# The end of a ConvGLU layer: the order of gates, additions and final scalings on VectorE, and five tiles scaled by ScalarE and GpSimd

## The chip, the cores and the metric

The kernel runs on 8 cores of one Trainium2 chip. Each core takes one element of the batch (2048 latent tokens of width 1024, 256 context tokens) through the whole layer; the cores exchange nothing. A core has five engines with a queue each, which they work off in order: TensorE (PE, matrix products), VectorE (DVE), ScalarE (ACT), GpSimd (POOL) and SyncE (SP, which issues transfers). They meet only at semaphores. The metric is the device time in microseconds (us) of the slowest core; lower is better. The median of the runs before is 1005.04 us, from 3 runs between 1002.82 and 1007.72.

## The reference

Per layer the reference normalises and modulates the tokens, mixes them with two groups of heads (mLSTM and windowed attention), adds the result, and then runs a channel mixer (ConvGLU) and a last norm. The change touches the end of the last two:

```python
def conv_glu(h, w_up, conv_w, conv_b, w_down):
    a, val = jnp.split(h @ w_up, 2, axis=-1)
    a = jax.nn.gelu(dwconv(a, conv_w, conv_b))
    return (a * val) @ w_down
...
    x = x + g_f * conv_glu(modulate(rmsnorm(x, norm_ffn[l]), sh_f, sc_f),
                           w_up[l], ffn_conv_w[l], ffn_conv_b[l], w_down[l])
...
return rmsnorm(x, final_norm)
```

`h` is 2048 x 1024, `w_up` 1024 x 5632, `w_down` 2816 x 1024; the convolution runs over three neighbouring tokens, channel by channel. The last norm divides each token by the root of its mean square and multiplies by the vector `final_norm`.

## The kernel before, in words

**Up pieces.** The 2816 hidden channels lie in 22 blocks of 128 (called c here), the tokens in 5 groups of 410 (g). `up_piece` makes one block for one group: eight matmuls give the gate half in a PSUM bank (L720, "an up block" in what follows), ScalarE applies the centre tap of the convolution and the bias (L1679), eight more matmuls give the value half, VectorE adds the two neighbouring taps (L1690, L1694), ScalarE applies the GELU (L1699), and VectorE multiplies with the value half and writes the gated product in bf16 (L1701, "the gate"). The product goes into a buffer that was once called qT or kT, and these are its names in a profile. Four generators work off the list of pieces side by side.

**Down blocks.** The 22 channel blocks form four groups, of 6, 6, 5 and 5. When a group is gated, `down_tile` goes through the 16 token tiles T of 128 rows; for each of two halves of 512 columns, `down_half` issues 6 or 5 matmuls into one bank (L1738, "a down block") and VectorE adds the bank to the residual stream (L1743, tile `x1_T`). The weights `wdb` come by a transfer on GpSimd's queue and are first multiplied by the modulation gate on GpSimd (L1638).

**Final tiles.** With the fourth group a tile is complete, and `fin_tile` takes it: ScalarE squares it and sums each row (L574), GpSimd makes the inverse root of the sum in two small instructions on one column (L578, L579), VectorE multiplies the tile by that column and by the norm vector `fnb` in one instruction (L1757, "the scaling"), and SyncE issues the transfer of the result (512 KB a tile). Two lanes, `fin_lane(0)` and `fin_lane(1)`, take the even and the odd tiles.

**What sets the order.** Nothing is ordered on the chip beyond the queues: a planner in the kernel's build writes each queue's order down once. Every lane of work is a generator that yields a request (an engine, what it needs, a rank) before it records its instructions. The planner (`KB.run`, `KB.start_of`) keeps an estimated time for each engine, takes for each engine the candidate that can start now with the lowest sum of lane rank and request rank, or, where none can, the one with the lowest estimated start plus ranks, and of the engines' candidates the one that starts first. Up lanes have the rank 0.5, the down lane -0.1, the final lanes -0.2. What a lane records between two yields stands in the queues at once: in `down_half` the addition was recorded together with the matmuls of its block, without a request of its own.

Of the kernel before, what the change touches and what calls it, by code (L numbers as in the profile page):

```python
# [9 lines left out]
AF = mybir.ActivationFunctionType  # L10
# [403 lines left out]
def build():  # L414
# [1297 lines left out]
    def down_tile(gi, T):  # L1712
        c0_, c1_ = GROUPS[gi]
        gs = range(T * 128 // GW, (T * 128 + 127) // GW + 1)
        last = gi == len(GROUPS) - 1
        b = None
        for half in range(2):
            yield Req("pe", [GK(gt_of[c], g) for c in range(c0_, c1_) if c in gt_of for g in gs], banks=1, slack=1.5,
                      when=lambda: all((c, g) in g_done for c in range(c0_, c1_) for g in gs) and all(c in wdb_of for c in range(c0_, c1_)))
            down_half(gi, T, half, gs)  # L1720
        d_done.add((gi, T))
        if T == NT - 1:
            for c in range(c0_, c1_):
                R_wdb.give(wdb_of[c])
                R_gT.give(gt_of[c])
        if last:
            tail.append(fin_tile(T))

    def down_half(gi, T, half, gs):
# [5 lines left out]
        def mm(e):  # L1735
            ins = None
            for i, c in enumerate(range(c0_, c1_)):
# [2 lines left out]
            return ins  # L1740
        kb.op("pe", mm, reads=[GK(k, g) for k in gk for g in gs] + ws, writes=[PS(b)], dur=t_pe(512, c1_ - c0_))
        xs = x1[T][:, half * 512:(half + 1) * 512]
        kb.op("dve", lambda e: e.tensor_tensor(xs, ps1(b), xs, ALU.add),  # L1743
              reads=[PS(b), ("x1_%d" % T, half)], writes=[("x1_%d" % T, half)], dur=t_dve(512))
        kb.give(b)
# [3 lines left out]
    def fin_tile(T):  # L1749
        si = NTT + NT + T  # L1750
        X1K = [("x1_%d" % T, 0), ("x1_%d" % T, 1)]
        yield Req("act", X1K)
        rms_ops(x1[T][:], X1K, si, sqf[:], "sqf")
        yield Req("pool", [("stat0", si)])
        rstd_op(si)
        yield Req("dve", [("stat1", si), "fnb"])
        kb.op("dve", lambda e: e.scalar_tensor_tensor(x1[T][:], x1[T][:], stat[:, 1, si:si + 1], fnb[:], ALU.mult, ALU.mult),  # L1757
              reads=X1K + [("stat1", si), "fnb"], writes=X1K, dur=1.28)
        yield Req("sp", X1K)
        kb.dma("sp", out_v[T], x1[T][:], reads=X1K, kbytes=512, final=True)  # L1760

# [16 lines left out]
    for i in range(2):  # L1778
        st.append((0.5, late_lane(up_lane)))
    st.append((-0.1, down_lane()))  # L1780
    st.append((-0.2, fin_lane(0)))
    st.append((-0.2, fin_lane(1)))
    kb.run(st)
    kb.wait_all("sp", kb.end_tokens)
    return kb.build()
# [101 lines left out]
```

How the kernel before makes its waits and increments, by code:

```python
            def emit(e, lst):  # L348
                for (waits, fn, inc) in lst:
                    for (k, v) in waits:
                        e.wait_ge(sems[k], v)
                    if fn is None:
                        continue
                    ins = fn(e)
                    ins.then_inc(sems[inc[0]], inc[1])
```

## Time and profile before

| what | value |
|---|---|
| median of the runs (3) | 1005.04 us |
| profiled execution, device time | 1002.84 us |
| span on its slowest core (core 5) | 1001.3 us |
| spans of the other cores | 989.1 to 996.4 us |
| busy share of the span: PE, DVE, ACT, POOL | 83%, 64%, 45%, 34% |
| TensorE between 600 and 977 us | never idle for long: 376.7 of 377 us busy |

The span counts from the first to the last instruction of one core; the device time of the same execution is 1.5 us longer. The table's shares are averages over the whole program. The stage that the change touches begins at 603 us with the first down block and goes to the end, and in the chain of waits (the path followed back from the last instruction) it consists of TensorE's two matmul lines alone until 970 us. A busy share of 64% on VectorE therefore says little by itself: what counts is when it is asked for something that TensorE or the end waits for.

### The profile page before, as it was taken

The numbers are of one execution on the slowest core, as the hardware profiler recorded it, in microseconds if no ns is written. First come the engines' busy times: TensorE is split into PE (matmuls) and PEld (weight loads), VectorE is DVE, ScalarE is ACT, GpSimd is POOL, SyncE is SP. The second block draws the span as 40 slices with busy tenths as digits, with TensorE's granted clock in tenths as the row PEclk, the third lists the DMA queues.
The fourth block names the chain that finished last, engine by engine and source line by source line (L and its number), as shares of the span: only waits on it lengthen the run. The fifth ranks groups of instructions, "written<-read, shape, count | busy, mean of one in ns | idle before, by whom it ended". The sixth has DMA issues, their size and how long they took to land.

```text
span 1001.3 us, 18479 instructions; the slowest of 8 cores (989.1 to 1001.3 us)
## 1 busy us (share of the span) xinstructions
PE 829.3 (83%) x5658; PEld 453.2 (45%) x5658; DVE 640.4 (64%) x1241; ACT 450.1 (45%) x779; POOL 343.6 (34%) x430
## 2 busy tenths in 40 slices
PE   0163699887789976567979999999999999999994
PEld 0132355544344434344544554455544555455551
DVE  0041478778877767577876765566655666667776
ACT  0365644464545556577886441134411343124442
POOL 2142477555221138576652540112201123011111
PEclk9996799989799997799999999999999999999998
DMA  9989969850000037522222941122311232001122
GB/s 145 213 203 193 145 73 139 97 93 11 6 12 12 18 53 103 78 80 75 81 75 58 175 81 30 22 43 48 53 28 22 38 64 47 0 12 64 63 106 105
DMA packets 65166, 74.29 MB, mean 74 GB/s; under 512 B 32176, under 2 KB 48560, under 8 KB 64688
## 3 DMA queue, kind: packets, MB, share of 16 engines
q0 software_dynamic: 27008, 37.79, 26.0%
q1 hardware_dynamic: 38064, 35.32, 14.0%
q8 instruction: 50, 0.82, 0.3%
q14 instruction: 44, 0.36, 0.1%
HBM read 95.60 MB, written 8.39 MB: 104 GB/s over the span
## 4 chain that ended last, share of the span: by engine, by line
PE 64%; DMA 13%; DVE 7%; issue 6%; ACT 4%; POOL 4%; SPq 1%; DVEq 0%; POOLq 0%; ACTq 0%
PE pp L720 42%; PE pp L1738 15%; DMA xbuf<-x 4%; DMA wada<-w_ada 3%; PE pp L1264 2%; DMA adst<-w_ada 2%; PE pp L1235 2%; DMA ymT<-ytm 1%; POOL vwb L1129 1%; DVE Cst L1149 1%; PE pp L645 1%; PE pp L1142 1%; SPq L210 1%; DMA xbuf<-ctx 1%; ACT pT L1240 1%
## 5 line engine op out<-in xcount | busy, mean ns | idle before, releaser
L720 PE MATMUL pp<-hxT,wub 128*128 128x410 bf16 (+3 forms) x1760 | 311.2, 337 | 0.6 <-ACT ytm L1491 0.6
L720 PEld LDWEIGHTS pp<-hxT,wub 128*128 128x128 bf16 x1760 | 171.3, 98 | 136.3 <-issue 1.9
L1679 ACT ACTIVATE fac<-pp,ffcw 128x410 f32<-128x410 f32 (+1 forms) x110 | 76.3, 694 | 151.0 <-PE pp L720 150.9
L1743 DVE TENSOR_TENSOR x<-pp,x 128x512 f32<-128x512 f32 x128 | 88.6, 692 | 84.6 <-PE pp L1738 84.6
L1699 ACT ACTIVATE fac<-fac 128x410 f32<-128x410 f32 (+1 forms) x110 | 59.9, 545 | 126.3 <-DVE fac L1694 126.1
L1738 PE MATMUL pp<-wdb,qT 128*128 128x512 bf16 x384 | 105.0, 383 | 4.8 <-DVE kT L1701 4.6
L1240 ACT ACTIVATE pT<-pp 128x1024 bf16<-128x1024 f32 x78 | 77.0, 1028 | 44.8 <-PE pp L1235 44.3
L1738 PE MATMUL pp<-wdb,kT 128*128 128x512 bf16 x320 | 90.4, 381 | 0.1
L1690 DVE SCALAR_TENSOR_TENSOR fac<-pp,ffcw,fac 128x410 f32<-128x410 f32 (+2 forms) x110 | 70.4, 640 | 26.2 <-ACT fac L1679 24.2
L1694 DVE SCALAR_TENSOR_TENSOR fac<-pp,ffcw,fac 128x410 f32<-128x410 f32 (+1 forms) x110 | 70.9, 644 | 11.8 <-DVE fac L1690 0.5
L578 POOL TENSOR_SCALAR stat<-stat 128x1 f32<-128x1 f32 x50 | 13.5, 270 | 176.2 <-ACT sqf L574 85.2
L210 POOL DMA_DIRECT2D wub<-w_up x22 | 12.3, 562 | 164.2 <-PE pp L720 164.2
L720 PE MATMUL pp<-hxT,wq 128*128 128x414 bf16 (+2 forms) x320 | 66.2, 359 | 0.8 <-DVE rt L734 0.5
L1738 PEld LDWEIGHTS pp<-wdb,qT 128*128 128x128 bf16 x384 | 37.6, 98 | 50.4 <-issue 6.6
L1638 POOL TENSOR_TENSOR wdb<-wdb,gfbc 128x1024 bf16<-128x1024 bf16 x22 | 47.1, 2154 | 28.9 <-DMA wdb<-w_down 28.8
L667 DVE TENSOR_SCALAR hxT<-pp,scsh 128x256 bf16<-128x256 bf16 (+1 forms) x73 | 27.9, 433 | 44.3 <-ACT hxT L664 41.8
L645 PE MATMUL pp<-identb,xnb 128*128 128x128 bf16 x144 | 15.1, 279 | 41.4 <-ACT xnb L618 32.7
L1738 PEld LDWEIGHTS pp<-wdb,kT 128*128 128x128 bf16 x320 | 31.4, 98 | 38.0 <-issue 1.5
L901 ACT ACTIVATE acc<-pp,qkcw 128x410 f32<-128x410 f32 (+2 forms) x44 | 29.9, 683 | 39.3 <-PE pp L720 31.8
L574 ACT ACTIVATE xnb<-xbuf 128x1024 bf16<-128x1024 f32 x18 | 19.0, 1055 | 60.5 <-DMA xbuf<-x 57.2
L1701 DVE TENSOR_TENSOR qT<-fac,pp 128x410 bf16<-128x410 f32 (+1 forms) x60 | 34.3, 576 | 17.4 <-PE pp L720 10.7
L1129 POOL TENSOR_TENSOR vwb<-v,gd 128x516 bf16<-128x516 bf16 x15 | 16.7, 1111 | 80.8 <-DVE v L1083 70.3
(169 smaller groups left out, 1435.8 us busy)
## 6 DMA issues: line engine op xcount, KB each, us to landing
wub<-w_up POOLq DMA_DIRECT2D x22, 512.0 KB, 5.3
xbuf<-x SPq DMA_DIRECT2D x16, 512.0 KB, 10.0
adst<-w_ada POOLq DMA_DIRECT2D x16, 512.0 KB, 8.4
x<-x SPq DMA_DIRECT2D x16, 512.0 KB, 3.7
out<-x SPq DMA_DIRECT2D x16, 512.0 KB, 2.7
wdb<-w_down POOLq DMA_DIRECT2D x22, 256.0 KB, 6.1
wada<-w_ada POOLq DMA_DIRECT2D x8, 512.0 KB, 17.4
wq<-w_qk POOLq DMA_DIRECT2D x8, 256.0 KB, 11.7
```

Source lines behind the costliest of these rows:

```text
L667: kb.op("dve", lambda e, c=c, src=src, d_=d_: e.tensor_scalar(d_, src, scsh[:, sc_i, c:c + 1], scsh[:, sh_i, c:c + 1], ALU.mult, ALU.add), ...
L720: ins = e.matmul(ps1(b)[:, c0:c0 + n], lhs(k), rhs(k), start=(k == 0), stop=(k == KC - 1))
L901: kb.op("act", lambda e: e.activation(ac[:, 0:m], ps1(b)[:, o0 - i0:o1 - i0], AF.Identity, bias=qkcw[:, j, 3:4], scale=qkcw[:, j, 1:2]), r ...
L1240: kb.op("act", lambda e: e.activation(bufof[pk][:].rearrange("p a c -> p (a c)"), ps2(b), AF.Exp, scale=0.125), reads=[PS(b), PS(b + 1)], ...
L1638: kb.op("pool", lambda e: e.tensor_tensor(wd[:], wd[:], gfbc[:], ALU.mult), reads=[w] + GF, writes=[w], dur=2.2)
L1679: kb.op("act", lambda e: e.activation(ac[:, 0:m], ps1(ba)[:, o0 - i0:o1 - i0], AF.Identity, bias=ffcw[:, c, 3:4], scale=ffcw[:, c, 1:2]), ...
L1690: kb.op("dve", lambda e: e.scalar_tensor_tensor(ac[:, s:m], ps1(ba)[:, o0 - i0 - 1 + s:o1 - i0 - 1], ffcw[:, c, 0:1], ac[:, s:m], ALU.mult ...
L1694: kb.op("dve", lambda e: e.scalar_tensor_tensor(ac[:, 0:m - s2], ps1(ba)[:, o0 - i0 + 1:o1 - i0 + 1 - s2], ffcw[:, c, 2:3], ac[:, 0:m - s2 ...
L1699: kb.op("act", lambda e: e.activation(ac[:, 0:m], ac[:, 0:m], AF.Gelu_apprx_tanh), reads=[ak], writes=[ak], dur=t_act(m, 0, False))
L1701: kb.op("dve", lambda e: e.tensor_tensor(gt[:, o0:o1], ac[:, 0:m], ps1(bv)[:, 0:m], ALU.mult), reads=[ak, PS(bv)], writes=[GK(gk, g)], dur ...
L1738: ins = e.matmul(ps1(b), bufof[gk[i]][:, T * 128:(T + 1) * 128], bufof[ws[i]][:, half * 512:(half + 1) * 512], start=(i == 0), stop=(c == ...
L1743: kb.op("dve", lambda e: e.tensor_tensor(xs, ps1(b), xs, ALU.add), reads=[PS(b), ("x1_%d" % T, half)], writes=[("x1_%d" % T, half)], dur=t ...
```

## The change

The addition of a down block now yields a request of its own to VectorE before it is recorded, with a rank of 0.3 on top of the lane's -0.1; so `down_half` has become a generator. The final lanes' rank rises from -0.2 to 0.3. And of the final tiles the odd ones below 11 (T = 1, 3, 5, 7 and 9: five, where the change's title says four) are no longer scaled by VectorE in one instruction: ScalarE multiplies the tile by the column of inverse roots (L1759 of the changed kernel), and GpSimd multiplies the result by `fnb` (L1762, "the product").

```diff
--- before.py
+++ after.py
@@ -1717,7 +1717,7 @@
         for half in range(2):
             yield Req("pe", [GK(gt_of[c], g) for c in range(c0_, c1_) if c in gt_of for g in gs], banks=1, slack=1.5,
                       when=lambda: all((c, g) in g_done for c in range(c0_, c1_) for g in gs) and all(c in wdb_of for c in range(c0_, c1_)))
-            down_half(gi, T, half, gs)
+            yield from down_half(gi, T, half, gs)
         d_done.add((gi, T))
         if T == NT - 1:
             for c in range(c0_, c1_):
@@ -1740,6 +1740,7 @@
             return ins
         kb.op("pe", mm, reads=[GK(k, g) for k in gk for g in gs] + ws, writes=[PS(b)], dur=t_pe(512, c1_ - c0_))
         xs = x1[T][:, half * 512:(half + 1) * 512]
+        yield Req("dve", [PS(b)], rank=0.3)
         kb.op("dve", lambda e: e.tensor_tensor(xs, ps1(b), xs, ALU.add),
               reads=[PS(b), ("x1_%d" % T, half)], writes=[("x1_%d" % T, half)], dur=t_dve(512))
         kb.give(b)
@@ -1753,9 +1754,16 @@
         rms_ops(x1[T][:], X1K, si, sqf[:], "sqf")
         yield Req("pool", [("stat0", si)])
         rstd_op(si)
-        yield Req("dve", [("stat1", si), "fnb"])
-        kb.op("dve", lambda e: e.scalar_tensor_tensor(x1[T][:], x1[T][:], stat[:, 1, si:si + 1], fnb[:], ALU.mult, ALU.mult),
-              reads=X1K + [("stat1", si), "fnb"], writes=X1K, dur=1.28)
+        if T % 2 and T < NT - 5:
+            yield Req("act", [("stat1", si)])
+            kb.op("act", lambda e: e.activation(x1[T][:], x1[T][:], AF.Copy, scale=stat[:, 1, si:si + 1]),
+                  reads=X1K + [("stat1", si)], writes=X1K, dur=t_act(1024, 1, False))
+            yield Req("pool", X1K + ["fnb"])
+            kb.op("pool", lambda e: e.tensor_tensor(x1[T][:], x1[T][:], fnb[:], ALU.mult), reads=X1K + ["fnb"], writes=X1K, dur=2.2)
+        else:
+            yield Req("dve", [("stat1", si), "fnb"])
+            kb.op("dve", lambda e: e.scalar_tensor_tensor(x1[T][:], x1[T][:], stat[:, 1, si:si + 1], fnb[:], ALU.mult, ALU.mult),
+                  reads=X1K + [("stat1", si), "fnb"], writes=X1K, dur=1.28)
         yield Req("sp", X1K)
         kb.dma("sp", out_v[T], x1[T][:], reads=X1K, kbytes=512, final=True)
 
@@ -1778,8 +1786,8 @@
     for i in range(2):
         st.append((0.5, late_lane(up_lane)))
     st.append((-0.1, down_lane()))
-    st.append((-0.2, fin_lane(0)))
-    st.append((-0.2, fin_lane(1)))
+    st.append((0.3, fin_lane(0)))
+    st.append((0.3, fin_lane(1)))
     kb.run(st)
     kb.wait_all("sp", kb.end_tokens)
     return kb.build()
```

The changed code's lines lie 1 to 8 further down: the addition is L1744 there, the scaling L1765. Three places on VectorE's queue show what the planner makes of it. In the rows, `x1_6_243` is the residual tile of T = 6 (the last number is the build's own), `fac` a float32 buffer of an up piece, `pp` one of four pairs of PSUM banks, `stat` the column of inverse roots.

The first place is the last gates before TensorE's last matmuls. Before, on VectorE, from the scaling of tile 9 on:

```order
L1757 SCALAR_TENSOR_TENSOR x1_9_246<-x1_9_246,stat_55,fnb_274 128x1024
L1757 SCALAR_TENSOR_TENSOR x1_10_247<-x1_10_247,stat_55,fnb_274 128x1024
L1757 SCALAR_TENSOR_TENSOR x1_11_248<-x1_11_248,stat_55,fnb_274 128x1024
L1701 TENSOR_TENSOR qT_137<-fac3_265,pp2 128x408
L1690 SCALAR_TENSOR_TENSOR fac4_266<-pp1,ffcw_49,fac4_266 128x408
L1694 SCALAR_TENSOR_TENSOR fac4_266<-pp1,ffcw_49,fac4_266 128x407
L1690 SCALAR_TENSOR_TENSOR fac2_264<-pp0,ffcw_49,fac2_264 128x408
L1694 SCALAR_TENSOR_TENSOR fac2_264<-pp0,ffcw_49,fac2_264 128x407
L1690 SCALAR_TENSOR_TENSOR fac0_262<-pp0,ffcw_49,fac0_262 128x408
L1694 SCALAR_TENSOR_TENSOR fac0_262<-pp0,ffcw_49,fac0_262 128x407
L1701 TENSOR_TENSOR qT_137<-fac4_266,pp1 128x408
L1701 TENSOR_TENSOR kT_140<-fac2_264,pp2 128x408
```

Now, on VectorE, from the last piece's taps on:

```order
L1690 SCALAR_TENSOR_TENSOR fac0_262<-pp1,ffcw_49,fac0_262 128x408
L1694 SCALAR_TENSOR_TENSOR fac0_262<-pp1,ffcw_49,fac0_262 128x407
L1744 TENSOR_TENSOR x1_9_246<-pp3,x1_9_246 128x512
L1765 SCALAR_TENSOR_TENSOR x1_8_245<-x1_8_245,stat_55,fnb_274 128x1024
L1744 TENSOR_TENSOR x1_9_246<-pp3,x1_9_246 128x512
L1744 TENSOR_TENSOR x1_10_247<-pp0,x1_10_247 128x512 x2
L1701 TENSOR_TENSOR kT_140<-fac0_262,pp1 128x408
L1744 TENSOR_TENSOR x1_11_248<-pp2,x1_11_248 128x512 x2
L1765 SCALAR_TENSOR_TENSOR x1_10_247<-x1_10_247,stat_55,fnb_274 128x1024
```

Before, three scalings, six taps and four gates stood between the additions of tiles 9 to 11 and those of tiles 12 to 15; now the last gate stands between additions of tiles 10 and 11, with one scaling (tile 8) and four additions between its taps and itself. On TensorE, six down blocks (tiles 9 to 11) now follow the last up block before the first block of tile 12.

The second place is the end of the queue. Before, on VectorE, the last four additions and the scalings:

```order
L1743 TENSOR_TENSOR x1_14_251<-pp0,x1_14_251 128x512
L1743 TENSOR_TENSOR x1_14_251<-pp1,x1_14_251 128x512
L1743 TENSOR_TENSOR x1_15_252<-pp2,x1_15_252 128x512
L1743 TENSOR_TENSOR x1_15_252<-pp3,x1_15_252 128x512
L1757 SCALAR_TENSOR_TENSOR x1_12_249<-x1_12_249,stat_55,fnb_274 128x1024
L1757 SCALAR_TENSOR_TENSOR x1_13_250<-x1_13_250,stat_55,fnb_274 128x1024
L1757 SCALAR_TENSOR_TENSOR x1_14_251<-x1_14_251,stat_55,fnb_274 128x1024
L1757 SCALAR_TENSOR_TENSOR x1_15_252<-x1_15_252,stat_55,fnb_274 128x1024
```

Now, on VectorE, from the scaling of tile 11 on:

```order
L1765 SCALAR_TENSOR_TENSOR x1_11_248<-x1_11_248,stat_55,fnb_274 128x1024
L1744 TENSOR_TENSOR x1_14_251<-pp0,x1_14_251 128x512
L1744 TENSOR_TENSOR x1_14_251<-pp1,x1_14_251 128x512
L1744 TENSOR_TENSOR x1_15_252<-pp2,x1_15_252 128x512
L1765 SCALAR_TENSOR_TENSOR x1_12_249<-x1_12_249,stat_55,fnb_274 128x1024
L1744 TENSOR_TENSOR x1_15_252<-pp2,x1_15_252 128x512
L1765 SCALAR_TENSOR_TENSOR x1_13_250<-x1_13_250,stat_55,fnb_274 128x1024
L1765 SCALAR_TENSOR_TENSOR x1_14_251<-x1_14_251,stat_55,fnb_274 128x1024
L1765 SCALAR_TENSOR_TENSOR x1_15_252<-x1_15_252,stat_55,fnb_274 128x1024
```

Before, all additions stood ahead of the last four scalings; now the scalings of tiles 11 and 12 stand among the additions, that of tile 12 between the two halves of tile 15.

The third place is the middle of the final tiles. Before, on VectorE, around the scaling of tile 6:

```order
L1743 TENSOR_TENSOR x1_7_244<-pp1,x1_7_244 128x512
L1743 TENSOR_TENSOR x1_7_244<-pp0,x1_7_244 128x512
L1743 TENSOR_TENSOR x1_8_245<-pp2,x1_8_245 128x512
L1743 TENSOR_TENSOR x1_8_245<-pp0,x1_8_245 128x512
L1757 SCALAR_TENSOR_TENSOR x1_6_243<-x1_6_243,stat_55,fnb_274 128x1024
L1757 SCALAR_TENSOR_TENSOR x1_7_244<-x1_7_244,stat_55,fnb_274 128x1024
```

Now, on VectorE, around the same scaling:

```order
L1744 TENSOR_TENSOR x1_6_243<-pp1,x1_6_243 128x512
L1744 TENSOR_TENSOR x1_7_244<-pp2,x1_7_244 128x512
L1765 SCALAR_TENSOR_TENSOR x1_6_243<-x1_6_243,stat_55,fnb_274 128x1024
L1690 SCALAR_TENSOR_TENSOR fac4_266<-pp1,ffcw_49,fac4_266 128x408
L1694 SCALAR_TENSOR_TENSOR fac4_266<-pp1,ffcw_49,fac4_266 128x407
L1744 TENSOR_TENSOR x1_7_244<-pp3,x1_7_244 128x512
```

Before, the additions of three tiles ran together and the scalings followed them; now the scaling of an even tile stands between the two additions of the next odd tile, with two taps behind it, and the odd tile's own scaling has left the queue. On GpSimd's queue the two small instructions of tiles 6 and 7 now stand between the product of tile 5 and that of tile 7, and the pattern is the same for 1, 3, 5 and 7; the product of tile 9 stands behind the inverse root of tile 10. Before, GpSimd had only the inverse roots there. On SyncE's queue only the transfers of tiles 9 and 10 change places.

## Rows read from the trace of the kernel before

**Rows 1.** the page's first line: span of the profiled core, and of all cores

```profile
span 1001.3 us, 18479 instructions; the slowest of 8 cores (989.1 to 1001.3 us)
```

**Rows 2.** windows from stretch to stretch: us, busy time by engine, clock, DMA share, GB/s

```profile
600.00:700.00 100.00, 100.00 (x530) 51.61 (x529) 60.05 (x96) 25.39 (x43) 13.02 (x12) 1.00 0.21 34
...
900.00:977.00 77.00, 77.00 (x416) 40.35 (x413) 60.51 (x89) 34.98 (x59) 11.04 (x24) 1.00 0.20 79
...
977.00:981.60 4.60, 0.00 (x0) 0.01 (x1) 4.16 (x8) 1.63 (x3) 0.00 (x0) 0.98 0.16 64
...
981.60:985.00 3.40, 3.38 (x9) 1.28 (x10) 0.69 (x1) 0.00 (x0) 0.00 (x0) 0.53 0.02 5
...
992.00:1001.30 9.30, 0.00 (x0) 0.00 (x0) 5.56 (x5) 1.15 (x2) 3.19 (x4) 0.66 0.56 226
```

**Rows 3.** the chain that ended last, in order of time: start us, us, what

```profile
886.82 11.15 PE pp L720 x64
...
963.61 6.49 PE pp L1738 x30
...
981.62 10.37 PE pp L1738 x40
```

**Rows 4.** VectorE's timeline around TensorE's stop: start us, us, engine, line, operation, tiles

```profile
970.80 2.47 DVE L1757 SCALAR_TENSOR_TENSOR x<-x,stat,fnb 128x1024 f32<-128x1024 f32 x2
...
974.24 1.28 DVE L1757 SCALAR_TENSOR_TENSOR x<-x,stat,fnb 128x1024 f32<-128x1024 f32 x1 [0.97 <-POOL stat L579]
...
975.45 0.57 DVE L1701 TENSOR_TENSOR qT<-fac,pp 128x408 bf16<-128x408 f32 x1
...
975.93 0.64 DVE L1690 SCALAR_TENSOR_TENSOR fac<-pp,ffcw,fac 128x408 f32<-128x408 f32 x1
...
976.67 0.64 DVE L1694 SCALAR_TENSOR_TENSOR fac<-pp,ffcw,fac 128x407 f32<-128x407 f32 x1
...
980.31 1.06 DVE L1701 TENSOR_TENSOR kT<-fac,pp 128x408 bf16<-128x408 f32 x2
```

**Rows 5.** TensorE's timeline: the first matmuls behind the stop

```profile
981.62 1.44 PE L1738 MATMUL pp<-wdb,qT 128*128 128x512 bf16 x3 [4.62 <-DVE kT L1701]
```

**Rows 6.** VectorE's timeline behind the last matmul

```profile
992.09 0.69 DVE L1743 TENSOR_TENSOR x<-pp,x 128x512 f32<-128x512 f32 x1 [0.39 <-PE pp L1738]
...
992.70 3.67 DVE L1757 SCALAR_TENSOR_TENSOR x<-x,stat,fnb 128x1024 f32<-128x1024 f32 x3
...
996.97 1.28 DVE L1757 SCALAR_TENSOR_TENSOR x<-x,stat,fnb 128x1024 f32<-128x1024 f32 x1 [0.60 <-POOL stat L579]
```

**Rows 7.** ScalarE's timeline behind the last matmul

```profile
992.93 1.06 ACT L574 ACTIVATE sqf<-x 128x1024 bf16<-128x1024 f32 x1 [1.01 <-DVE x L1743]
```

**Rows 8.** GpSimd's timeline: the inverse roots of tile 12 and of tile 15

```profile
987.77 0.22 POOL L578 TENSOR_SCALAR stat<-stat 128x1 f32<-128x1 f32 x1 [13.70 <-ACT sqf L574]
...
988.14 0.57 POOL L579 TENSOR_TENSOR stat<-stat,nhalf 128x1 f32<-128x1 f32 x1
...
994.24 1.01 POOL L578 TENSOR_SCALAR stat<-stat 128x1 f32<-128x1 f32 x1 [1.22 <-ACT sqf L574]
...
995.40 1.39 POOL L579 TENSOR_TENSOR stat<-stat,nhalf 128x1 f32<-128x1 f32 x1
```

**Rows 9.** GpSimd's groups by form: products of two SBUF tiles, xcount, busy us and mean ns

```profile
L1638 POOL TENSOR_TENSOR wdb<-wdb,gfbc 128x1024 bf16<-128x1024 bf16 x22 | 47.1, 2154 | 28.9 <-DMA wdb<-w_down 28.8
...
L1485 POOL TENSOR_TENSOR hsum<-hsum,og 128x512 f32<-128x512 f32 x16 | 18.5, 1155 | 6.9 <-ACT hsq L1477 6.9
```

**Rows 10.** one source line, GpSimd's part: duration ns min/median/max

```profile
L1304 POOL TENSOR_TENSOR wout<-wout,gabc x4: 2127/2597/3080, 360.4 to 388.5; 128x1024 bf16<-128x1024 bf16 x4
```

**Rows 11.** ScalarE's groups by form: scaling a tile by a column

```profile
L1539 ACT ACTIVATE xn<-x,stat 128x1024 bf16<-128x1024 f32 x16 | 18.5, 1153 | 3.0 <-POOL stat L579 3.0
```

**Rows 12.** one source line on VectorE, both inputs in SBUF: duration ns min/median/max

```profile
L929 DVE SCALAR_TENSOR_TENSOR kT<-cth,acc x10: 575/779/1448, 69.8 to 195.4; 128x410 bf16<-128x410 f32 x8, 128x408 bf16<-128x408 f32 x2
```

**Rows 13.** GpSimd's timeline: scaling of the last down-projection weights

```profile
891.27 2.14 POOL L1638 TENSOR_TENSOR wdb<-wdb,gfbc 128x1024 bf16<-128x1024 bf16 x1 [3.31 <-DMA wdb<-w_down]
```


## The prediction, on record before the changed kernel ran

> **What bounds the kernel now.** I first read the spans and the windows. The profiled core ran for 1001.3 us [rows 1]. From the first down blocks to 977 us TensorE has no gap that could be filled: in the rows shown, 100.00 of 100 us and 77.00 of 77 us are busy at full clock [rows 2]. VectorE is busy 60 of those 77 us, ScalarE 35, GpSimd 11. So moving work between those three engines is worth nothing there unless it creates a wait on TensorE; the sum of TensorE's matmuls is the same in both kernels, up blocks of 11.15 / 8 = 1.39 us and last-group down blocks of 6.49 / 6 = 1.08 us [rows 3].
>
> Then I looked for where TensorE is idle. There are two places. From 977.0 to 981.6 us it does nothing [rows 2], and its timeline says for what: 4.62 us, for a gate [rows 5]. VectorE's timeline shows why the gate was late [rows 4]. At 970.80 us two scalings start, and the third waits at the queue's head 0.97 us for its inverse root and ends at 975.5 us. Only then come a gate, three pairs of taps and the last gates; the last of these ends at 981.37 us, and TensorE starts 0.25 us behind it. These are scalings of tiles that nobody waits for, ahead of gates for which TensorE waits. The second place is the tail of 9.30 us behind the last matmul [rows 2]: addition, square, inverse root, scaling, transfer of tile 15.
>
> The stop costs more than its length. The granted clock is 0.53 from 981.6 to 985.0 us and was 1.00 before it [rows 2], that is about 1.2 in place of 2.4 GHz after an idle stretch. The 40 matmuls behind the stop take 10.37 us; at the rate of the blocks before it they would take 40 x 6.49 / 30 = 8.65 us [rows 3]. The difference is 1.72 us.
>
> **The change part by part.** *The stop.* By the new order, TensorE has six down blocks (tiles 9 to 11) between the end of its last up block, which I call U, and the first block that needs the last gate: 6 x 1.08 = 6.48 us. Where is that gate? VectorE gets to it after the scaling of tile 8 and three additions, and that scaling needs an inverse root that GpSimd computes behind the product of tile 7. This is a ring that turns once for two tiles: product, GpSimd's two small instructions for the even tile, VectorE's scaling, two taps, the odd tile's second addition, its square on ScalarE, its inverse root, ScalarE's scaling, the next product. I price it from rows:
> - the product: not in the trace. The nearest are GpSimd's product of two 128x1024 bf16 tiles, 2.15 us, and the float32 one of half the size, 1.155 us, which doubled is 2.31 [rows 9]. Below, 2.13 us is the shortest of four others of 128x1024, and 3.08 the longest [rows 10]. I take 2.15, since size and line match, and keep 2.1 to 3.1.
> - inverse root 0.10 + 0.94 us (987.77 to 988.71) [rows 8]; about 0.18 us from engine to engine, as 996.79 to 996.97 [rows 6, 8];
> - scaling on VectorE 1.21 us from start to start (974.24 to 975.45), taps 0.74 + 0.64 us [rows 4];
> - addition to square 0.84 us, square to inverse root 1.31 us [rows 6, 7, 8], inverse root 0.94 us, handing on 0.18 us;
> - ScalarE's scaling: 1.15 us for the like instruction that writes bf16 [rows 11], handing on 0.18 us. Writing float32 could make it a little longer; I add nothing, and the margin below would bear 0.2.
>
> Sum 2.15 + 1.04 + 0.18 + 1.21 + 1.38 + 0.84 + 1.31 + 0.94 + 0.18 + 1.15 + 0.18 = 10.56 us. TensorE needs for two tiles 4 down and 4 up blocks, 4.32 + 5.56 = 9.88 us. So the ring falls behind by 0.7 us a turn, 2.0 us in the three turns from tile 1 to tile 7. The second block of tile 7 ends four up and two down blocks before U, at U - 7.7; its addition starts 2.0 us late, at about U - 5.6. From there: square, inverse root, ScalarE's scaling (0.84 + 1.31 + 0.94 + 0.18 + 1.15 + 0.18 = 4.6) put the product at U - 1.0; product, tile 8's inverse root and handing on (3.37) put tile 8's scaling at U + 2.4; scaling, three additions of 0.61 (992.09 to 992.70 [rows 6]), the gate's 0.57 [rows 4] and 0.25 to TensorE make U + 6.3. TensorE asks at U + 6.48. The gate is in time by 0.2 us, so I cost it at zero: the stop goes, 4.62 us, and with it the slow matmuls behind it, 1.72 us. Elsewhere the gates have several blocks of lead. What is late next is this same ring.
>
> *ScalarE and GpSimd.* Five scalings by a column (5.8 us) and five products (10.8 us) are added, five scalings of 1.28 us leave VectorE. ScalarE and GpSimd were busy 35 and 11 of 77 us [rows 2]; they carry this, and only its order in the ring costs.
>
> *The tail.* Two effects. The scaling of tile 12 now stands between the halves of tile 15. The first half's addition would start 0.99 us before the end of the last matmul (1.08 earlier than 0.09 us after it), the scaling follows 0.61 us later and lasts 1.21, so the last addition starts at +0.83 us in place of +0.09: 0.74 us lost. If the scaling of tile 11 has left a backlog (two scalings of 1.2 us against the 0.47 us that each of three blocks of 1.08 us leaves beside an addition), another 1.0 us. Against it, the inverse root of tile 15 was held up before: its two instructions took from 994.24 to 996.79 us, 2.55 us, while three scalings ran on VectorE to 996.37; the unhindered pair took 0.94 [rows 6, 8]. Now only two scalings stand behind the last addition. They end 3.1 us after it starts, the root then takes 0.8 us more, and tile 15's scaling can start 4.1 us after that addition in place of 4.88 (992.09 to 996.97): 0.8 us regained. Taken alone that gives -0.1 to +0.9 us. The product of tile 9 adds to it: it stands on GpSimd behind tile 10's root and ahead of those of tiles 11 to 15, and can push these and the scaling of tile 11 by up to 2.1 us. I take +1.1 us, between, with ends -0.1 and +3.0.
>
> *The rest.* On GpSimd's weight queue the last weights' load waits for group three's last down block. In the row their scaling is done at 893.41 us, 6.6 us after that block's end at 886.82, and eight up blocks (to 897.97) lie over it [rows 3, 13]. In the new order seven up blocks, 9.76 us, lie there: 3 us are left, so zero. The added request for each addition delays bank returns; with 8 banks and VectorE at 60 of 77 us busy I cost it at zero, too.
>
> **Sum.** -4.6 - 1.7 + 1.1 = -5.2 us. The profiled execution would go from 1002.84 to 997.6 us; it lies 2.2 us under the median of the runs, and from that median, 1005.04 us, I predict 999.8 us.
>
> **The rivals.**
> *1. The ring is longer than I think.* Each of the products of tiles 1, 3, 5 and 7 lengthens it by the same amount, and past 0.2 us of margin TensorE stands at the last gate. A product of 2.31 us gives 4 x 0.16 - 0.2 = 0.4 us, one of 3.08 us 3.5 us: 1000.2 to 1003.3 us, in the middle 1001.8. For it: the rows' spread [rows 10]. Against it: of that line's four the shortest is at 2.13.
> *2. A collision at tile 9.* The scaling of tile 10 on VectorE and the product of tile 9 on GpSimd are both released at about the same moment (a root on one side, ScalarE's scaling on the other). Two such instructions do hold each other up: GpSimd's small instruction on one column took 1.01 us in place of 0.22 while scalings ran on VectorE [rows 8], and a VectorE instruction with two SBUF inputs took 1.448 us where the shortest took 0.575 [rows 12]. If the product goes first, VectorE stands up to 2.1 us with the additions of tiles 12 to 15 behind it, and the tail takes its upper end: +3.0 in place of +1.1, 1001.7 us. Against it: the blocks leave VectorE 0.47 us each to catch up. The Trainium skill says the same as a rule (SBUF — State Buffer, "SBUF: two separate sides"): VectorE instructions with two SBUF inputs and GpSimd's instructions take a shared pair of ports as an exclusive lock, whoever is first, for the whole instruction. By that rule the collision costs a whole product, or a whole scaling if VectorE is first; the rows agree that one waits for the other.
> *3. Slower than before.* The same ring, if the products are held up so far that TensorE waits longer at the last gates than it did: break-even at (5.2 + 0.2) / 4 = 1.35 us more, a product of 3.5 us, and at 4.8 us the time is 0.5% above the median, 1010 us. Nothing in the rows is that long; the longest product is 3.08 us.
> *4. It doesn't show.* The wait of 4.6 us goes, but comes back elsewhere, as in the weights' 3 us of cover or in TensorE's waits for banks, and the tail takes the rest: 1004 us.
>
> **How the numbers follow.** Forecast 0.52 (own range 997 to 1002), ring 0.18 (1001.8), collision 0.14 (1001.7), no effect 0.09 (1004), slower 0.07. A change under 0.5% (5.0 us) can't be told from none with this kernel. The forecast lies just beyond this bound; runs of one kernel spread by 4.9 us, and their medians by less. I give faster by over 0.5% 0.49: seven tenths of the forecast's 0.52, and four in ten of the two rivals with a small price (0.36 + 0.13). Slower by over 0.5% gets 0.06, nearly all of the slower rival. The rest, 0.45, is within. The range reaches from 995.5 (no cost in the tail, and a low median) to 1005 us, taking in all but the slower rival.
>
> **What would show it.** Right: TensorE busy without a gap from 600 us to its last matmul, the clock at 1.00 to the end, the last matmul 5 to 6.5 us earlier, the tail between 9.2 and 12.3 us; the products near 2.15 us. Wrong: an idle stretch on TensorE before tile 12's first block with a gate as its cause (the ring), products over 2.5 us, a scaling on VectorE of over 2 us (collision), a wait for a bank or for weights, or a tail of over 13 us.

## The result and the profile after

In the first comparison (six runs of each kernel) the kernel before had a median of 1002.67 us (1001.11 to 1007.72) and the changed one 996.47 us (995.61 to 999.42): a ratio of 0.9924, 95% interval 0.9897 to 0.9951. A second comparison, with more runs, stands below: 0.9953 (0.9933 to 0.9973). The change makes the kernel faster by about half a per cent; the forecast was 999.8 us, 5.2 us under the median that was known then. In some executions, of either kernel, one half of the chip shows a lower granted clock and takes several per cent longer; all medians here leave these out.

The profiled run of the changed kernel took 995.61 us. The page's first line, which answers to [rows 1]:

```profile
span 994.1 us, 18515 instructions; the slowest of 8 cores (983.7 to 994.1 us)
```

The windows after, with the columns of [rows 2]:

```profile
600.00:700.00 100.00, 100.00 (x531) 51.67 (x530) 59.59 (x96) 24.73 (x41) 12.87 (x12) 1.00 0.20 35
...
900.00:970.00 70.00, 69.94 (x372) 36.08 (x371) 48.02 (x75) 32.51 (x53) 19.30 (x24) 1.00 0.16 59
970.00:976.00 6.00, 6.00 (x29) 2.60 (x28) 5.04 (x8) 3.84 (x6) 1.81 (x5) 1.00 0.41 162
976.00:984.00 8.00, 6.65 (x31) 2.84 (x29) 8.00 (x9) 2.90 (x6) 5.56 (x6) 1.00 0.36 145
984.00:994.10 10.10, 0.00 (x0) 0.00 (x0) 6.05 (x6) 2.30 (x4) 3.13 (x5) 0.60 0.62 249
```

TensorE is busy to 982.65 us without a stop, and the granted clock is 1.00 to there; the window of before in which TensorE was busy for 0.00 us, and the one at a clock of 0.53, are gone. The chain of waits shows the same, one piece where [rows 3] had two with the stop between them:

```profile
967.52 15.15 PE pp L1738 x70
```

Seventy matmuls take 15.15 us, 0.216 us each; before, the last forty alone took 10.37 us, 0.26 us each. Now the place where the stop was. VectorE's timeline after (start us, us, engine, line, operation), which answers to [rows 4 and 6]:

```profile
970.04 1.28 DVE L1765 SCALAR_TENSOR_TENSOR x<-x,stat,fnb 128x1024 f32<-128x1024 f32 x1 [0.29 <-POOL stat L579]
971.24 1.88 DVE L1744 TENSOR_TENSOR x<-pp,x 128x512 f32<-128x512 f32 x3
973.04 0.57 DVE L1701 TENSOR_TENSOR kT<-fac,pp 128x408 bf16<-128x408 f32 x1
...
975.73 3.47 DVE L1765 SCALAR_TENSOR_TENSOR x<-x,stat,fnb 128x1024 f32<-128x1024 f32 x1 [0.93 <-ACT x L1759]
979.12 2.47 DVE L1744 TENSOR_TENSOR x<-pp,x 128x512 f32<-128x512 f32 x4
...
985.70 0.68 DVE L1744 TENSOR_TENSOR x<-pp,x 128x512 f32<-128x512 f32 x1
986.30 2.46 DVE L1765 SCALAR_TENSOR_TENSOR x<-x,stat,fnb 128x1024 f32<-128x1024 f32 x2
989.73 1.28 DVE L1765 SCALAR_TENSOR_TENSOR x<-x,stat,fnb 128x1024 f32<-128x1024 f32 x1 [0.97 <-POOL stat L579]
```

TensorE's timeline after: the last two matmuls of tile 11, the first block that needs the last gate, and the last matmuls. It answers to [rows 5]:

```profile
973.40 0.59 PE L1738 MATMUL pp<-wdb,kT 128*128 128x512 bf16 x2
973.86 0.81 PE L1738 MATMUL pp<-wdb,qT 128*128 128x512 bf16 x3
...
982.05 0.59 PE L1738 MATMUL pp<-wdb,kT 128*128 128x512 bf16 x2
```

The last gate ends at 973.61 us and TensorE goes on at 973.86, the 0.25 us later that it took before, too. There is no bracket of idle time, but nothing was to spare: two matmuls from 973.40 on, 0.216 us apart, put the block at 973.83, so it began 0.03 us late. Behind it one scaling, that of tile 10, takes 3.47 us in place of 1.28. GpSimd's timeline after shows what ran beside it:

```profile
935.11 2.38 POOL L1762 TENSOR_TENSOR x<-x,fnb 128x1024 f32<-128x1024 f32 x1 [1.68 <-DVE fac L1694]
...
944.86 2.36 POOL L1762 TENSOR_TENSOR x<-x,fnb 128x1024 f32<-128x1024 f32 x1 [1.50 <-ACT x L1759]
...
955.56 2.36 POOL L1762 TENSOR_TENSOR x<-x,fnb 128x1024 f32<-128x1024 f32 x1 [1.57 <-ACT x L1759]
...
966.47 2.37 POOL L1762 TENSOR_TENSOR x<-x,fnb 128x1024 f32<-128x1024 f32 x1 [1.50 <-ACT x L1759]
...
975.76 2.35 POOL L1762 TENSOR_TENSOR x<-x,fnb 128x1024 f32<-128x1024 f32 x1 [0.21 <-ACT x L1759]
978.20 1.08 POOL L578 TENSOR_SCALAR stat<-stat 128x1 f32<-128x1 f32 x1
...
987.83 1.01 POOL L578 TENSOR_SCALAR stat<-stat 128x1 f32<-128x1 f32 x1 [1.26 <-ACT sqf L574]
988.99 0.57 POOL L579 TENSOR_TENSOR stat<-stat,nhalf 128x1 f32<-128x1 f32 x1
```

The product of tile 9 runs from 975.76 to 978.11 us, and the scaling ends 1.09 us behind it: VectorE stood 2.2 us, although the scaling's recorded start is the earlier one by 0.03 us. All eight cores show the same, within 0.02 us. The next small root instruction, 978.20, takes 1.08 us in place of 0.22 beside the rest of that scaling.

To compare kernels whose spans scatter, I cut the span at the first down block. "Stage" is what lies behind it, "TensorE's part" the stretch from there to the end of the last matmul, "tail" the rest, all as the median of the eight cores. The cores of the changed kernel agree to 0.4 us in the stage; those of the kernel before lie 1.7 us apart, all of it in TensorE's part. Their slow stretch behind the stop differs: the granted clock was back at 1.00 after 3.4 us on core 1, and at 0.50 for 5.8 us on core 2 (rows in the last section).

| kernel | first down block | TensorE's part | tail | stage |
|---|---|---|---|---|
| before | 594.6 (591.5 to 603.5) | 388.8 | 9.4 | 398.2 |
| before, profiled again | 600.1 (596.0 to 602.0) | 389.3 | 9.4 | 398.7 |
| after | 595.7 (589.7 to 600.1) | 382.5 | 11.5 | 394.0 |
| after, again | 593.0 (586.3 to 604.1) | 382.5 | 11.5 | 394.0 |

So TensorE's part got 6.3 us shorter (6.8 against the second profile), the tail 2.1 longer, and the stage 4.2 us shorter (4.7). What lies ahead of the stage moves by up to 18 us from core to core and run to run, and the time is that of the slowest core.

### The profile page after: what moved, and what is told of

Same layout as the page of the kernel before. It is cut to its first block, busy times and chain, and to the rows that moved or that the text cites. A ratio compares the mean times of both kernels' runs of the same rounds, so it can differ in the third digit from the quotient of the medians.

```text
span 994.1 us, 18515 instructions; the slowest of 8 cores (983.7 to 994.1 us)
## 1 busy us (share of the span) xinstructions
PE 826.5 (83%) x5658; PEld 450.6 (45%) x5658; DVE 632.3 (64%) x1236; ACT 454.3 (46%) x784; POOL 352.6 (35%) x435
## 4 chain that ended last, share of the span: by engine, by line
PE 63%; DMA 14%; DVE 7%; issue 6%; ACT 4%; POOL 4%; SPq 0%; DVEq 0%; ACTq 0%; POOLq 0%
PE pp L720 42%; PE pp L1738 15%; DMA xbuf<-x 4%; DMA adst<-w_ada 3%; DMA wada<-w_ada 3%; DMA ymT<-ytm 2%; PE pp L1264 2%; PE pp L1235 1%; PE pp L645 1%; DVE Cst L1149 1%; DMA xbuf<-ctx 1%; POOL vwb L1129 1%; DMA kaT<-krb 1%; ACT xnb L618 1%; PE pp L1142 1%
## 5 line engine op out<-in xcount | busy, mean ns | idle before, releaser
L720 PE MATMUL pp<-hxT,wub 128*128 128x410 bf16 (+3 forms) x1760 | 325.6, 337 | 1.4 <-ACT ytm L1491 1.4
L1744 DVE TENSOR_TENSOR x<-pp,x 128x512 f32<-128x512 f32 x128 | 87.3, 687 | 69.2 <-PE pp L1738 69.1
L1694 DVE SCALAR_TENSOR_TENSOR fac<-pp,ffcw,fac 128x410 f32<-128x410 f32 (+1 forms) x110 | 70.9, 644 | 11.5
## 6 DMA issues: line engine op xcount, KB each, us to landing
wq<-w_qk POOLq DMA_DIRECT2D x8, 256.0 KB, 11.3
```

The lines of the kernel that those rows point to most:

```text
L720: ins = e.matmul(ps1(b)[:, c0:c0 + n], lhs(k), rhs(k), start=(k == 0), stop=(k == KC - 1))
L1694: kb.op("dve", lambda e: e.scalar_tensor_tensor(ac[:, 0:m - s2], ps1(ba)[:, o0 - i0 + 1:o1 - i0 + 1 - s2], ffcw[:, c, 2:3], ac[:, 0:m - s2 ...
```

## The experiments

**Timed again, beside three variants.** On one chip the kernel before had a median of 1001.43 us over 27 runs.

*The changed kernel again.*

> The changed kernel itself, beside the kernel before on one chip. In the profiles the stage from the first down block to the last instruction went from 398.2 to 394.0 us (medians of the 8 cores): TensorE's part 6.3 us shorter, the tail 2.1 us longer. Theory A: nothing else changed, and what the medians showed beyond 4.2 us is scatter of the part ahead of the stage, whose end lies between 590 and 604 us from core to core and run to run. Then this time lies 3 to 5.5 us under the median of the kernel before (ratio 0.9945 to 0.997), and the stage is 394.0 us again. Rival B: the part ahead of the stage got faster, too: 6 to 8 us under (ratio 0.992 to 0.994), and the first down blocks start 2 to 3 us earlier than in the kernel before.

996.76 us over 11 runs, ratio 0.9953 (0.9933 to 0.9973): 4.7 us between the medians, theory A. The mean span of a core in these runs fell from 993.75 to 989.58 us, by 4.2; the stage alone fell by 4.2 to 4.7. What lies ahead of the stage is therefore the same in both, within half a microsecond, and the -6.2 us of the first comparison holds about 2 us of scatter.

*The new order, without the split.* All tiles scaled by VectorE:

```diff
-        if T % 2 and T < NT - 5:
+        if False:
```

> The additions' own request and the final lanes' rank alone; all 16 tiles are scaled by VectorE again. Theory A: the order of gates against additions and scalings takes the stop away by itself, and the split to ScalarE and GpSimd only adds the collision at tile 9. Then TensorE's part is as short as in the changed kernel (382.5 us, clock 1.00 to the end), the tail falls from 11.5 to 9.5 to 10.5 us, the stage to 392 to 393 us, and the time is 1 to 2 us under the changed kernel's. Rival B: VectorE needs the 6.4 us that five scalings take from it; without the split a gate comes late, TensorE waits 2 us or more ahead of its last blocks, and the stage is 396 us or more.

995.72 us, ratio 0.9938 (0.9915 to 0.9961): 1.0 us under the changed kernel, which the times alone can't tell apart. The stage can: TensorE's part is 382.5 us as in the changed kernel, the tail 10.03. So theory A: the order alone takes away the stop, and ScalarE and GpSimd relieve nothing that matters. With the split the stage is 1.4 us longer.

*Four tiles in place of five.* Tile 9 goes back to VectorE:

```diff
-        if T % 2 and T < NT - 5:
+        if T % 2 and T < NT - 7:
```

> As the changed kernel, but tile 9 is scaled by VectorE; products on GpSimd for tiles 1, 3, 5 and 7 alone. Theory A: the product of tile 9 collides with the scaling of tile 10 (3.47 us in place of 1.28) and with nothing else the tail has got longer. Then no scaling on VectorE takes over 1.4 us, the tail goes from 11.5 to 9.5 to 10.5 us, the stage from 394.0 to 392 to 393 us. Rival B: the tail is longer because scalings stand among the last additions; then it stays over 11 us and the stage is 393.5 us or more.

996.26 us, ratio 0.9954 (0.9931 to 0.9978), which can't be told from the changed kernel's. The trace can: no scaling is held up. One source line of this kernel, the scalings on VectorE, duration ns min/median/max:

```profile
L1765 DVE SCALAR_TENSOR_TENSOR x<-x,stat,fnb x12: 1274/1284/1286, 933.3 to 993.1; 128x1024 f32<-128x1024 f32 x12
```

The tail is 10.15 us, 0.1 over the one without any product. Four of the five products cost the stage 0.1 us, and with the fifth it is 1.3 us longer. That 1.3 isn't the price of the collision alone, and the run doesn't rule out rival B: the planner writes another order here. Four scalings stand behind the last addition on VectorE in this kernel and in the one without the split, three in the changed kernel. No run has the changed kernel's order without a collision. That the scaling was held up for 2.19 us is read from its own row.

*`fnb` in PSUM for the last four scalings.* The order alone, and a copy of `fnb` that ScalarE writes into two PSUM banks once the fourth group's down blocks of tile 8 are recorded:

```diff
+        if T >= 12:
+            yield Req("dve", [("stat1", si)], when=lambda: "b" in fnp)
+            pb = fnp["b"]
+            kb.op("dve", lambda e: e.scalar_tensor_tensor(x1[T][:], x1[T][:], stat[:, 1, si:si + 1], ps2(pb), ALU.mult, ALU.mult), ...
...
+        yield Req("act", ["fnb"], banks=2, when=lambda: (3, 8) in d_done)
+        pb = kb.take(2)
+        kb.op("act", lambda e: e.copy(ps2(pb), fnb[:]), reads=["fnb"], writes=[PS(pb), PS(pb + 1)], dur=1.1)
```

> As the run with the ranks alone, but ScalarE copies the norm vector into a free pair of PSUM banks when tile 8 is down, and the scalings of tiles 12 to 15 read it there: one input from SBUF, one from PSUM, the same sum. Theory A: VectorE's scaling and GpSimd's small instructions hold each other up because the scaling reads two SBUF tiles. Then the last inverse roots take 0.22 and 0.57 us with no long ones (1.0 to 1.4 us) among tiles 12 to 15, and the tail is 0.8 to 1.5 us shorter than with the ranks alone. Rival B: any work on VectorE holds GpSimd up, or the long ones have another cause: then they stay at 1.0 us, and the tail is the same or, with a slower read from PSUM, longer.

995.24 us, ratio 0.9932 (0.9908 to 0.9956), the lowest median, though not one that can be told from the order alone; the tail is 9.06 us, 1.0 shorter than with the order alone, whose order on VectorE it shares. First the tail of the order alone, VectorE's timeline:

```profile
986.71 2.47 DVE L1765 SCALAR_TENSOR_TENSOR x<-x,stat,fnb 128x1024 f32<-128x1024 f32 x2
989.78 1.28 DVE L1765 SCALAR_TENSOR_TENSOR x<-x,stat,fnb 128x1024 f32<-128x1024 f32 x1 [0.60 <-POOL stat L579]
991.67 1.28 DVE L1765 SCALAR_TENSOR_TENSOR x<-x,stat,fnb 128x1024 f32<-128x1024 f32 x1 [0.60 <-POOL stat L579]
```

and GpSimd's in the same stretch:

```profile
986.81 1.26 POOL L578 TENSOR_SCALAR stat<-stat 128x1 f32<-128x1 f32 x1 [1.26 <-ACT sqf L574]
988.22 1.39 POOL L579 TENSOR_TENSOR stat<-stat,nhalf 128x1 f32<-128x1 f32 x1
989.69 0.22 POOL L578 TENSOR_SCALAR stat<-stat 128x1 f32<-128x1 f32 x1
990.06 1.43 POOL L579 TENSOR_TENSOR stat<-stat,nhalf 128x1 f32<-128x1 f32 x1
```

Then the same two with `fnb` in PSUM, VectorE:

```profile
983.73 4.84 DVE L1760 SCALAR_TENSOR_TENSOR x<-x,stat,pp 128x1024 f32<-128x1024 f32 x4
```

and GpSimd:

```profile
983.82 0.22 POOL L578 TENSOR_SCALAR stat<-stat 128x1 f32<-128x1 f32 x1 [1.26 <-ACT sqf L574]
984.19 0.57 POOL L579 TENSOR_TENSOR stat<-stat,nhalf 128x1 f32<-128x1 f32 x1
985.27 0.22 POOL L578 TENSOR_SCALAR stat<-stat 128x1 f32<-128x1 f32 x1 [0.51 <-ACT sqf L574]
985.64 0.57 POOL L579 TENSOR_TENSOR stat<-stat,nhalf 128x1 f32<-128x1 f32 x1
```

With both inputs in SBUF the scalings hold up the roots: the first small instruction takes 1.26 us in place of 0.22, the second 1.39 and 1.43 in place of 0.57, and the last two scalings wait 0.60 us each for their root. With one input in PSUM the scalings last as long (4.84 / 4 = 1.21 us), the roots run beside them at 0.22 and 0.57, and the four scalings follow each other without a wait. That is theory A. The Trainium skill (SBUF — State Buffer, "SBUF: two separate sides") has this as a rule, an exclusive lock between GpSimd's instructions and VectorE's with two SBUF inputs, held for the whole instruction by the one that starts first; these rows agree on the lock, and so do the 3.47 us above; but there the scaling that waited had the earlier recorded start by 0.03 us, so at that distance the rows don't bear out who goes first.

**The parts of the order apart.** These kernels, and those with a longer ring below, were run once each, on another chip, where the kernel before took 1008.03 us; I read the stage, not the time.

*The split alone*, in the order of before (the same if/else as in the change, nothing else):

```diff
+        if T % 2 and T < NT - 5:
+            yield Req("act", [("stat1", si)])
...
+            yield Req("pool", X1K + ["fnb"])
...
+        else:
```

> The kernel before with the split of the five tiles alone: additions recorded with their blocks and the final lanes' rank at -0.2 as before. Theory A: the stop comes from the order, not from VectorE's load. Then TensorE still stops for a gate ahead of its last blocks for 4 to 6 us, the granted clock falls behind it, and the stage is 398 to 400 us. Rival B: 6.4 us less work on VectorE is enough; the stop is under 1.5 us and the stage under 395 us.

Stage 399.2 us, TensorE's part 389.65: nothing gained, theory A. The waits of its TensorE (what waited for what: us in total, times, longest), and a scaling on VectorE ahead of the last gates:

```profile
PE pp L1738 <- DVE kT L1701: 5.4, 1, 5.4
```

```profile
974.53 3.07 DVE L1764 SCALAR_TENSOR_TENSOR x<-x,stat,fnb 128x1024 f32<-128x1024 f32 x1
```

The product of tile 9 holds up a scaling in this run too, by 1.79 us, and ahead of the gates. Without that the stop would have been shorter, by at most those 1.79 us; by this estimate 3.6 us or more of it would be left.

*The requests for the additions alone*: all scaling on VectorE, and the final lanes' rank of before (against the changed kernel).

```diff
-        if T % 2 and T < NT - 5:
+        if False:
...
-    st.append((0.3, fin_lane(0)))
-    st.append((0.3, fin_lane(1)))
+    st.append((-0.2, fin_lane(0)))
+    st.append((-0.2, fin_lane(1)))
```

> The additions' own request alone, final lanes at rank -0.2, all tiles scaled by VectorE. Theory A: the request is what lets gates go ahead of additions, so the stop goes (TensorE's part 382.5 us), and the rank of the final lanes decides the tail only: scalings ahead of the last additions make it 13 to 16 us, the stage 396 to 398.5. Rival B: without the rank the scalings stay ahead of the gates, the stop stays at 3 us or more.

Stage 396.7 us: TensorE's part is 382.5, so the stop goes by the requests alone, but the tail is 14.2 us, theory A. VectorE's timeline at its end:

```profile
989.22 1.28 DVE L1765 SCALAR_TENSOR_TENSOR x<-x,stat,fnb 128x1024 f32<-128x1024 f32 x1 [0.97 <-POOL stat L579]
991.10 1.28 DVE L1765 SCALAR_TENSOR_TENSOR x<-x,stat,fnb 128x1024 f32<-128x1024 f32 x1 [0.60 <-POOL stat L579]
992.30 2.48 DVE L1744 TENSOR_TENSOR x<-pp,x 128x512 f32<-128x512 f32 x4
996.15 1.28 DVE L1765 SCALAR_TENSOR_TENSOR x<-x,stat,fnb 128x1024 f32<-128x1024 f32 x1 [1.38 <-ACT sqf L574]
998.41 1.28 DVE L1765 SCALAR_TENSOR_TENSOR x<-x,stat,fnb 128x1024 f32<-128x1024 f32 x1 [0.97 <-POOL stat L579]
```

Four additions, of blocks that TensorE had long finished, stood behind scalings that waited for their roots. So the parts of the change make up the stage step by step: the requests take it from 398.2 to 396.7, the final lanes' rank to 392.55, the split back to 394.0.

**The ring, made longer.** A multiplication of 128x256 into an unused tile, 0.60 to 0.62 us on GpSimd, stands behind the products of tiles 1, 3, 5 and 7 (its output is used by nothing):

```diff
+            if T < 9:
+                kb.op("pool", lambda e: e.tensor_tensor(junk[:], fnb[:, 0:256], fnb[:, 0:256], ALU.mult), ...
```

> The changed kernel, with one more product of 128x256 float32 (about 0.7 us, into a tile that nobody reads) on GpSimd right behind each of the products of tiles 1, 3, 5 and 7. The queues are otherwise the same. Theory A, the ring: product, inverse root, scaling, taps, addition, square, root, ScalarE's scaling turn slower than TensorE needs for two tiles, so that each delay is carried on to the next turn. Then TensorE stops before tile 12's first block for 2.3 to 3 us (4 x 0.7, no margin left), and its part is 384.8 to 385.5 us and more where the clock falls. Rival B: each turn has slack, only the last product counts: 0.4 to 0.8 us, 383 us.

TensorE's timeline, at the block that needs the last gate and at the two matmuls ahead of it:

```profile
980.39 0.59 PE L1739 MATMUL pp<-wdb,kT 128*128 128x512 bf16 x2
982.75 0.81 PE L1739 MATMUL pp<-wdb,qT 128*128 128x512 bf16 x3 [1.77 <-DVE kT L1702]
```

The same behind the product of tile 7 alone (`if T == 7`):

> As the run with a longer ring, but with the additional product of 128x256 behind the product of tile 7 alone. Both theories: TensorE stops 0.5 to 0.8 us before tile 12's first block (its margin is about zero in the changed kernel's trace); the run before it is to be read against this one: four times as much if the delays add up, the same if they don't.

```profile
980.92 0.59 PE L1739 MATMUL pp<-wdb,kT 128*128 128x512 bf16 x2
981.96 0.81 PE L1739 MATMUL pp<-wdb,qT 128*128 128x512 bf16 x3 [0.44 <-DVE kT L1702]
```

The recorded end of a matmul lies 0.16 us behind the next one's start (each record is 0.38 us long, the starts are 0.216 apart), so a bracket is too small by that much. Counted from start to start, with two matmuls at 0.216 us, the block was due at 980.82 and came at 982.75 with four lengthenings, 1.93 us late; with one it was due at 981.35 and came at 981.96, 0.61 late, as expected; in the changed kernel it came 0.03 late. So the changed kernel's ring has no margin, and one lengthening of 0.61 us is paid nearly in full. Four cost 1.93 us, 3.2 times as much: under the expected 2.3 to 3, but far over rival B's one, so three of the four add up, which only a ring does. These are one core's figures; in the median of the eight cores TensorE's part grew by 1.9 and 0.6 us. The slack that takes up most of the first lengthening is in the first turn, from the product of tile 1 to that of tile 3: it grew by 0.17 us, to 9.92, the two turns behind it by 0.58 each.

**Before once more, and tile 9 alone.**

> The kernel before, profiled a second time. Theory A (the last stage, from the first down block to the last instruction, is a fixed property of the kernel, and what differs from run to run lies ahead of it): the stage takes 398.2 us +- 0.3 in the median of the cores, TensorE's part of it 388.8, the tail 9.4, while the first down blocks start anywhere between 589 and 604 us. Rival B (the stage itself scatters by microseconds, and the first profile of before caught a long one): a stage that differs by over 1 us from 398.2.

Stage 398.7 us, TensorE's part 389.3, tail 9.4 (in the table above). The stage is 0.5 us over 398.2, outside theory A's 0.3 and inside rival B's 1 us: it is not quite fixed. It scatters by 1.6 to 1.7 us from core to core in both profiles, where the first down block scatters by 12 us within the first of them.

For the last kernel the condition of the split is `if T == 9:`.

> Only tile 9 is scaled by ScalarE and GpSimd, all others by VectorE: the order at the end of VectorE's queue is that of the changed kernel, without the four products before. Theory A (the tail's growth comes from the one product of tile 9 that meets the scaling of tile 10, not from the four earlier ones): one scaling of over 3 us, TensorE's part 382.5 us, a tail of 11.2 to 11.7 us. Rival B (the late ring of the four earlier products pushes the tail): no scaling over 1.3 us and a tail of 9.9 to 10.4 us, as with no product at all.

TensorE's part 382.5, tail 10.88 us: neither theory's number. VectorE's order at the end is the changed kernel's, with three scalings behind the last addition. VectorE's timeline where the two meet:

```profile
983.29 1.28 DVE L1765 SCALAR_TENSOR_TENSOR x<-x,stat,fnb 128x1024 f32<-128x1024 f32 x1 [0.41 <-POOL stat L579]
984.50 1.88 DVE L1744 TENSOR_TENSOR x<-pp,x 128x512 f32<-128x512 f32 x3
988.00 1.28 DVE L1765 SCALAR_TENSOR_TENSOR x<-x,stat,fnb 128x1024 f32<-128x1024 f32 x1 [1.62 <-POOL stat L579]
```

and GpSimd's:

```profile
983.45 3.35 POOL L1762 TENSOR_TENSOR x<-x,fnb 128x1024 f32<-128x1024 f32 x1 [0.33 <-ACT x L1759]
```

Here the scaling came 0.16 us before the product, went first, and the product took 3.35 us; the root behind it was late, and VectorE waited 1.62 us for that root. The collision is there without the four earlier products, but the other way round, and the tail is 0.6 us shorter than the changed kernel's. With a recorded lead of 0.16 us the scaling goes first, with 0.03 it doesn't; the ring shifts the two by that much.

## Why the prediction was off, step by step

- **The stop, 4.62 us, and the slow clock behind it, 1.72 us: right, the close fit in part by luck.** The sum was 6.34; in the median of the cores TensorE's part got 6.3 us shorter against the first profile of before and 6.8 against the second, and on the core that the sum was read from, 6.0 (388.5 to 382.5). On the six cores whose records are complete the stop is alike, 4.62 to 4.64 us, but the slow stretch behind it cost 1.5 to 2.9 us, counted from start to start (forty matmuls in 9.9 to 11.3 us, against 8.4 in the changed kernel). The new order does it (the order alone has the same 382.5 us), and the clock is 1.00 to the last matmul.
- **The ring: right in its mechanism, but without the margin of 0.2 us.** The gate was forecast 0.2 us early and came 0.03 us late. The product takes 2.36 us, not the 2.15 of the bf16 row, and that 0.21 is the margin; the nearest row by type and bytes, 2 x 1.155 = 2.31 [rows 9], was the better one. That this cost nothing is luck. A turn is 10.7 to 10.9 us (955.56 - 944.86, 966.47 - 955.56), not 10.56, but the first is only 9.75 (944.86 - 935.11), no longer than TensorE's 9.88: from tile 1 to tile 7 the ring falls back 31.36 - 3 x 9.88 = 1.7 us, where I had 2.0. So a longer product is not paid four times, as rival 1 had it: four lengthenings of 0.61 us cost 1.93.
- **ScalarE, GpSimd, the weights' load, the banks, at zero: right**; four products cost the stage 0.1 us. That the split gains nothing was right too: no term of the sum came from it.
- **The tail, +1.1 us: mis-sized; it was +2.1.** Rival 2 is what happened, to which I gave 0.14, and one of my own signs of being wrong, a scaling of over 2 us, is there with 3.47. The order of the tail was worked out well: the last addition was to start 0.83 us behind the last matmul without a collision, and started at 985.70 - 982.64 = 3.06; the 2.2 us more are the 2.19 by which tile 10's scaling was too long (3.47 - 1.28), as VectorE never stands idle between the two. From that addition to tile 15's scaling it is 4.03 us, forecast 4.1. The argument against the rival, that each block leaves VectorE 0.47 us to catch up, failed: 2.19 us would have needed four or five blocks, and the scalings of tiles 11 and 12 took the room (979.12 to 985.70 us without a gap).
- **The level, "from that median, 1005.04 us, I predict 999.8 us": this step failed.** The time came out at 996.47 us, 3.3 under the forecast and just under its own range of 997 to 1002. Of these 3.3 us 2.4 are the level: the median of three runs, which spread by 4.9 us, lay 2.4 us over the 1002.67 of six runs and 3.6 over the 1001.43 of the 27 in the second comparison. The sum had been made against the profiled run, 1002.84 us, and gave 997.6, 1.1 over the result; I then carried it to the median of the three. The other 1 us (-6.2 in place of -5.2) isn't the change's either: in the stage the change is worth 4.2 to 4.7 us, less than the 5.2 forecast because of the tail, and the rest of the -6.2 is scatter ahead of the stage. So "within 0.5%" and "faster" were nearly even, as I gave them, because the effect itself lies at that bound.

No run shows why the first down block starts anywhere between 586 and 608 us on different cores, nor why the slow stretch of before lasts longer on some cores than on others; both stay open.

## What to carry to other kernels

Where an engine stands still, look in the queue of the engine it waits for, for work that nobody waits for yet; putting it behind the awaited work was worth all of the gain here, and the kernel that also shares it out to two more engines has less of it. Before giving GpSimd an elementwise product, list what VectorE runs at that moment with both inputs in SBUF: either one may stand for nearly the whole of the other's instruction (2.19 of 2.35 us and 0.99 of 1.28 here), and one input in PSUM avoided it. Three runs of a program whose slowest core varies by microseconds don't give its level to better than a few microseconds: widen the range by that, and judge a change of 5 us by the stage that it touches. And count a stop of TensorE from start to start, not from the recorded end.

## What the runs showed of the hardware that was not expected

- A stop of 1.77 us (the longer ring; brackets here as recorded) left the granted clock at 1.00 behind it, and so did 0.44 us; the stops of 4.62 and 5.41 us were followed by 3.4 us at 0.53 and 3.5 us at 0.50. The windows of the longer ring around its stop, and behind them the one of the split alone, each in a fence of its own (columns as in [rows 2]):

```profile
980.90:982.70 1.80, 0.09 (x1) 0.00 (x0) 1.80 (x4) 1.64 (x3) 0.27 (x2) 1.00 0.73 291
982.70:986.00 3.30, 3.25 (x16) 1.51 (x17) 2.36 (x3) 2.80 (x5) 2.71 (x4) 1.00 0.02 5
```

```profile
985.30:988.80 3.50, 3.50 (x9) 1.27 (x10) 0.69 (x1) 0.00 (x0) 0.00 (x0) 0.50 0.02 5
```

- How long the lower clock lasts behind the same stop differs from core to core. The kernel before, core 1 (its stop ends at 969.42 us) and core 2 (at 970.19):

```profile
972.80:976.00 3.20, 3.20 (x16) 1.47 (x15) 1.89 (x3) 1.15 (x2) 0.37 (x2) 1.00 0.00 0
```

```profile
972.80:976.00 3.20, 3.20 (x9) 1.12 (x8) 1.18 (x2) 0.43 (x1) 0.00 (x0) 0.50 0.00 0
```

- Instructions on a single column are held up for most of a scaling, too: GpSimd's root of 128x1, 0.22 us alone, took 1.0 to 1.26 us beside scalings with two SBUF inputs, and 0.22 beside the same scalings with one input in PSUM.
